# A Mamba-2 scan inside a two-block decoder kernel: the running sums of its steps go through DRAM once instead of being broadcast by TensorE for each group

## The chip, the cores and the metric

The kernel runs on one core of one Trainium2 chip. The metric is the device time of one launch in microseconds, the median of three runs: 2607.42 us (2606.34 to 2607.58).

## The reference, cut to what matters

The whole program is two transformer blocks on 256 tokens of width 2048: first a block with two layers of differential and latent attention, then a hybrid block in which a Mamba-2 scan and a dilated attention stand side by side, followed by an MLP. The change touches the scan only:

```
dt = softplus(dt_raw + dt_bias)                       # (256 tokens, 32 heads)
a_cs = cumsum(dt * a) within chunks of 128 tokens     # 2 chunks
decay_in[i, j] = exp(a_cs[i] - a_cs[j]) for j <= i    # 128 x 128 for each head and chunk
cb[i, j] = C_i . B_j                                  # for each of 8 groups of 4 heads
y_diag = (cb * decay_in) @ (x * dt)
y = y_diag + y_off + d_skip * x                       # y_off: what chunk 0 passes to chunk 1
y = rmsnorm_by_group(y * silu(z)) * ssm_norm_w
```

The kernel treats the two chunks as one run of 256 tokens: for each head it makes three blocks of 128 x 128 (keys of chunk 0 to queries of chunk 0, keys of chunk 0 to queries of chunk 1, keys of chunk 1 to queries of chunk 1), so that y_off is the second block.

## The kernel before

Nearly all of the time is dense projections. Every weight chunk (128 x 1024 f32, two k-tiles of a 512-wide unit) comes by a DMA of SP into a ring of four slots (`raw`), is rounded by ScalarE to `w_hi` (L850, `round_chunk`) and split by VectorE into `w_lo` = raw - w_hi (L1204, `split_chunk`), and TensorE then makes 12 or 24 products from it. Each engine's program is written out in order, with semaphores between them, so an engine that waits holds up all that is behind it. Work that is not dense is hung into the dense units as hooks, one slot to a chunk: in slot j of a unit ScalarE rounds and VectorE splits the chunk four places on, both only when TensorE has finished chunk j (`used`), and then each engine runs its hook of this slot.

The scan is hung into the four units `o_att` (the output projection of the dilated attention: 32 chunks, 32 slots). Its 8 groups of 4 heads have a slot for the scores and a later one for the rest, by `SCAN_AT`: (1, 5), (5, 8), (9, 12), (12, 15), (17, 21), (21, 24), (25, 28), (28, 31).

- Score slot of group g. TensorE (`scan_score`, L745) waits until VectorE has read the group before (`decayed`), makes C.B into PSUM `pa` bank 0 (L751, L752, semaphore `cb_made`), and then 8 products of one column of `dA`, broadcast, with the triangular matrix (L756, `rows_made`): they put the running sum of each head, as a row over the queries, on all 128 partitions of banks 1 and 2. An f32 product shows as two matmul records, so these are 128 records in all. VectorE masks C.B into `c_m` (L1620 to L1622), then makes 12 blocks `dec` = min(row - own sum, 0) (L1630; the row from PSUM, the own sum one number on each partition), `decayed`; ScalarE takes the exponential of all of it (L1114); VectorE multiplies by `c_m` (L1635), `masked`.
- Second slot. TensorE (`scan_apply`) waits for `masked` and for `scan_x` and makes y (L768 to L770, `scan_y`). VectorE adds it (L1606), gates it (L1612), ScalarE squares it (L890), VectorE scales the sum (L1254), GpSimd takes the power -1/2 (L1727), VectorE writes the normed y (L1616, `scan_out`).
- GpSimd makes the inputs of group g, x * dt and d_skip * x (L1765 and L1769, two products each, `scan_x`), when `scan_y` and `scan_out` of the group before are there: they use one buffer.

`dA` and the sums `acs` are made in the units `conv` ahead of `o_att`: `dt_sums` in slot 19 of their last 32, three products on TensorE (L718 to L720) and three small VectorE instructions (L1572 to L1574, `dt_sums_out`). `b_hi`, an array of 128 x 2048 f32, is idle between the first block and the MLP.

Of the kernel before, what the change touches and what calls it, by code (L numbers as in the profile page):

```python
# [7 lines left out]
F32 = mybir.dt.float32  # L8
F32R = mybir.dt.float32r
ALU = mybir.AluOpType  # L10
ACT = mybir.ActivationFunctionType

P = 128
D = 2048
S = 256
T = S // P
# [16 lines left out]
SH, SG, HPG, SN = 32, 8, 4, 128  # L33
# [92 lines left out]
def build(nc, x, layer_c, w_in, w_uq, w_ukv, w_out, rel_table, block_c, rows_c, w_in_2,  # L126
          w_out_2, w_up, w_down, c_ident, c_tri, c_mask, c_bucket, c_rope, out):
    with ExitStack() as ctx:
# [3 lines left out]
        def sem(name):  # L132
            return ctx.enter_context(nc.semaphore(name))

        pe, act, dve, pool, sp = nc.tensor, nc.scalar, nc.vector, nc.gpsimd, nc.sync
# [6 lines left out]
        b_hi = sb("b_hi", [P, 8, S], F32R)  # L142
# [3 lines left out]
        tri = sb("tri", [P, P])  # L146
        ones = sb("ones", [P, P])
# [9 lines left out]
        def cut(at, *shape):  # L157
            n = math.prod(shape)
            assert at + n <= ARENA, (at, n)
            ap = arena[:, at:at + n]  # L160
            if len(shape) == 2:
                return ap.rearrange("p (a b) -> p a b", b=shape[1])
            if len(shape) == 3:
                return ap.rearrange("p (a b c) -> p a b c", b=shape[1], c=shape[2])
            return ap

        def flat(ap):
            return ap.rearrange("p a s -> p (a s)")

        pg = ctx.enter_context(nc.psum_tensor("pg", [P, 2, 2, 512], F32))  # L170
        pa = ctx.enter_context(nc.psum_tensor("pa", [P, 4, 512], F32))
        bias_dram = nc.dram_tensor("bias_scratch", (P, DH, 512), F32, kind="Internal").ap()


# [27 lines left out]
        dt_turned, dt_step, dt_exp, dt_ready, dt_summed, dt_sums_out = (  # L202
            sem(n) for n in ("dt_turned", "dt_step", "dt_exp", "dt_ready", "dt_summed", "dt_sums_out"))
        xs_turned, xs_copied, z_gate = sem("xs_turned"), sem("xs_copied"), sem("z_gate")
        cb_made, rows_made, decayed, scan_exp, masked, scan_x, scan_y, y_made = (
            sem(n) for n in ("cb_made", "rows_made", "decayed", "scan_exp", "masked", "scan_x",
                             "scan_y", "y_made"))
        y_gated, y_squared, scan_out = sem("y_gated"), sem("y_squared"), sem("scan_out")
        hidden_r, hidden = sem("hidden_r"), sem("hidden")
# [32 lines left out]
        dt_f = cut(16896, S)  # L242
# [4 lines left out]
        dA = cut(A + 4 * n2, T, SH)  # L247
        acs = cut(A + 5 * n2, 3, SH)
        aneg = cut(A + 7 * n2, SH)
        xbc = cut(4 * 1024, 32, S)  # L250
        xs = cut(17 * 1024, T, D)
        G = 12 * 1024
        c_m = cut(G + 256, 3 * P)
        dec = cut(G + 1024, HPG, 3 * P)
        xdt = cut(G + 2560, T, HPG, HD)
# [16 lines left out]
        def turn_source(l):  # L272
# [5 lines left out]
                       ap=[[DH * 512 - 1, P], [512, DH], [1, S]])  # L278
# [92 lines left out]
        def pe_program():  # L371
# [116 lines left out]
            for h in range(DH):  # L488
                if h >= 4:
                    pe.wait_ge((bias_act, bias_dve)[h % 2], (h - 4) // 2 + 1)  # L490
                pe.matmul(pa[:, h % 4, :], table[0:33, h:h + 1].to_broadcast([33, P]), bucket[0:33, :],
                          start=True, stop=True).then_inc(bias_made, 1)
# [206 lines left out]
            for t in range(T):  # L699
                ins = pe.transpose(pa[:, 3, t * SH:(t + 1) * SH], dt_f[0:SH, t * P:(t + 1) * P],  # L700
                                   ident[0:SH, 0:SH])
# [14 lines left out]
            def dt_sums():  # L716
                pe.wait_ge(dt_ready, 1)
                pe.matmul(pa[:, 3, 0:SH], tri[:, :], dA[:, 0, :], start=True, stop=True)  # L718
                pe.matmul(pa[:, 3, SH:2 * SH], tri[:, :], dA[:, 1, :], start=True, stop=True)
                pe.matmul(pa[:, 3, 2 * SH:3 * SH], ones[:, :], dA[:, 0, :], start=True,  # L720
                          stop=True).then_inc(dt_summed, 1)

            att_tiles = [v2t[:, t, :] for t in range(T)]

# [20 lines left out]
            def scan_score(g):  # L745
                b_g, c_g = xbc[:, 16 + g, :], xbc[:, 24 + g, :]
                if g == 0:
                    pe.wait_ge(evac_a, OUT_A["conv", 7])
                if g:
                    pe.wait_ge(decayed, g)  # L750
                pe.matmul(pa[:, 0, 0:S], b_g[:, 0:P], c_g[:, 0:S], start=True, stop=True)  # L751
                pe.matmul(pa[:, 0, S:S + P], b_g[:, P:S], c_g[:, P:S], start=True, stop=True).then_inc(cb_made, 1)  # L752
                for r in range(HPG):
                    for t in range(T):
                        h = g * HPG + r
                        ins = pe.matmul(pa[:, 1 + r // 2, (r % 2) * S + t * P:(r % 2) * S + (t + 1) * P],  # L756
                                        dA[:, t, h:h + 1].to_broadcast([P, P]), tri[:, :],
                                        start=True, stop=True)
                ins.then_inc(rows_made, 1)

            def scan_apply(g):
                pe.wait_ge(masked, g + 1)
# [423 lines left out]
        def dve_program():  # L1186
# [382 lines left out]

            def dt_sums():  # L1570
                dve.wait_ge(dt_summed, 1)
                dve.tensor_copy(acs[:, 0, :], pa[:, 3, 0:SH])  # L1572
                step(dve.tensor_copy(acs[:, 2, :], pa[:, 3, SH:2 * SH]))
                dve.tensor_tensor(acs[:, 1, :], acs[:, 0, :], pa[:, 3, 2 * SH:3 * SH],  # L1574
                                  ALU.subtract).then_inc(dt_sums_out, 1)
# [26 lines left out]
            def scan_slot(slot):  # L1602
                for g, (score_at, apply_at) in enumerate(SCAN_AT):
                    if slot == apply_at:
                        dve.wait_ge(scan_y, g + 1)
                        dve.tensor_tensor(yb, yb, pa[:, 3, :].rearrange("p (t c) -> p t c", t=T),  # L1606
                                          ALU.add).then_inc(y_made, 1)
                        dve.wait_ge(y_made, g + 1)
                        if g == 0:
                            dve.wait_ge(z_gate, 1)  # L1610
                        zg = z[:, :, g * HPG * HD:(g + 1) * HPG * HD]
                        dve.tensor_tensor(yb, yb, zg, ALU.mult).then_inc(y_gated, 1)  # L1612
                        dve.wait_ge(y_squared, g + 1)
                        power(stat[:, 28:30], HPG * HD)
                        for t in range(T):
                            ins = dve.tensor_scalar(zg[:, t, :], yb[:, t, :], stat[:, 30 + t:31 + t], None, ALU.mult)  # L1616
                        ins.then_inc(scan_out, 1)
                    if slot == score_at:
                        dve.wait_ge(cb_made, g + 1)
                        dve.tensor_tensor(c_m[:, 0:P], pa[:, 0, 0:P], tri[:, :], ALU.mult)  # L1620
                        dve.tensor_copy(c_m[:, P:S], pa[:, 0, P:S])
                        dve.tensor_tensor(c_m[:, S:S + P], pa[:, 0, S:S + P], tri[:, :], ALU.mult)  # L1622
                        dve.wait_ge(rows_made, g + 1)
                        if g:
                            dve.wait_ge(scan_y, g)
                        for r in range(HPG):
                            h = g * HPG + r
                            for blk, t in ((0, 0), (1, 1), (2, 1)):
                                at = (r % 2) * S + t * P
                                ins = dve.tensor_scalar(dec[:, r, blk * P:(blk + 1) * P],  # L1630
                                                        pa[:, 1 + r // 2, at:at + P], acs[:, blk, h:h + 1], 0.0,
                                                        ALU.subtract, ALU.min)
                        ins.then_inc(decayed, 1)
                        dve.wait_ge(scan_exp, g + 1)
                        dve.tensor_tensor(dec, dec, c_m.unsqueeze(1).to_broadcast([P, HPG, 3 * P]),  # L1635
                                          ALU.mult).then_inc(masked, 1)
# [82 lines left out]
        def pool_program():  # L1719
# [31 lines left out]
                power(r1, ss2)  # L1751
            power(r2, ss2)

            for g in range(SG):
                if g:
                    pool.wait_ge(scan_y, g)
                    pool.wait_ge(scan_out, g)
                else:

                    pool.wait_ge(xs_copied, 8)  # L1760
                    pool.wait_ge(turned, TURN["att"] + UC)
                x_g = xs[:, :, g * HPG * HD:(g + 1) * HPG * HD].rearrange("p t (r c) -> p t r c", r=HPG)
                for t in range(T):
                    dt_g = dt[:, t, g * HPG:(g + 1) * HPG].unsqueeze(2).to_broadcast([P, HPG, HD])
                    pool.tensor_tensor(xdt[:, t, :, :], x_g[:, t, :, :], dt_g, ALU.mult)  # L1765
                for t in range(T):
                    ds_g = bc[:, B_DS + g * HPG:B_DS + (g + 1) * HPG].unsqueeze(2).to_broadcast([P, HPG, HD])
                    yt = yb[:, t, :].rearrange("p (r c) -> p r c", r=HPG)
                    ins = pool.tensor_tensor(yt, x_g[:, t, :, :], ds_g, ALU.mult)  # L1769
                ins.then_inc(scan_x, 1)  # L1770
                power(stat[:, 30:32], stat[:, 28:30])
# [98 lines left out]
```

## Time and profile before

| | us |
|---|---|
| median of 3 runs | 2607.42 |
| the profiled execution | 2607.32 |
| its span, first to last instruction | 2605.5 |
| TensorE busy | 2495.7 |
| VectorE busy | 1469.0 |
| ScalarE busy | 1142.5 |
| GpSimd busy | 50.2 |
| matmul records of L756 (128), busy | 17.2 |

The profile is of one execution. Times of a row are microseconds from the start of the span, durations of one instruction are nanoseconds where the heading says so. A row of the timeline merges equal neighbours: its duration is from the first start to the last end, and successive instructions overlap a little at their ends, so the distance between two is less than the duration of one. "Idle before" is time in which the engine had nothing running, with what ended it.

### The profile page before, as it was taken

Reading aid. Unit: us, or ns where it says so; the run is one execution under the profiler, and the core shown is the slowest. Engines: PE = TensorE matmul, PEld = TensorE weight load, DVE = VectorE, ACT = ScalarE, POOL = GpSimd, SP = SyncE. Lnnn points to the kernel's source line nnn. Section 1 sums busy time; section 2 is a strip of 40 time slices with the busy share of each in tenths; the row PEclk is TensorE's granted clock in tenths of the full one; section 3 lists DMA queues with packets and bytes.
Section 4 is the critical chain, followed back from the end, with each engine's and each line's share of the span. In section 5 each row is a group of like instructions: output and inputs, shape, how many; then the busy total and the mean of one; then the engine's idle time right before and its main releaser. Section 6 shows DMA issues by size and latency. Waiting matters only on the chain.

```text
span 2605.5 us, 36939 instructions
## 1 busy us (share of the span) xinstructions
PE 2495.7 (96%) x15360; PEld 2225.9 (85%) x15360; DVE 1469.0 (56%) x2210; ACT 1142.5 (44%) x1636; POOL 50.2 (2%) x75
## 2 busy tenths in 40 slices
PE   8999989899998998999999998999799999999997
PEld 6988877798887778998788998878799999989896
DVE  4445655544566555444455666775555556565555
ACT  4345544443454444333344334444444444444443
POOL 0000000000000000000000000210000000000000
PEclk9999989999999999999999999999899999999998
DMA  6665543456554444666654554335456666666663
GB/s 227 184 193 159 160 138 113 146 175 189 170 163 130 138 148 143 185 180 192 170 145 142 165 168 145 119 127 177 144 184 186 189 186 192 187 188 187 190 189 129
DMA packets 251315, 432.70 MB, mean 166 GB/s; under 512 B 27916, under 2 KB 53004, under 8 KB 250125
## 3 DMA queue, kind: packets, MB, share of 16 engines
q1 hardware_dynamic: 249216, 420.86, 53.6%
q0 software_dynamic: 832, 4.61, 0.5%
q10 hardware_dynamic: 1100, 4.88, 0.5%
q8 instruction: 121, 1.98, 0.3%
q14 instruction: 46, 0.37, 0.0%
HBM read 426.10 MB, written 4.19 MB: 165 GB/s over the span
## 4 chain that ended last, share of the span: by engine, by line
PE 59%; DVE 7%; ACT 2%; issue 1%; POOL 0%; ACTq 0%
PE pg L416 10%; PE pg L417 10%; PE pg L418 10%; PE pg L396 9%; PE pg L398 9%; PE pg L397 9%; DVE w_lo L1204 2%; DVE arena L1597 1%; DVE arena L1630 1%; ACT w_hi L850 1%; PE pa L450 1%; DVE arena L1588 0%; DVE arena L1635 0%; ACT arena L890 0%; ACT arena L1114 0%
## 5 line engine op out<-in xcount | busy, mean ns | idle before, releaser
L1204 DVE TENSOR_TENSOR w_lo<-raw,w_hi 128x1024 fp32r<-128x1024 f32 (+1 forms) x801 | 971.6, 1221 | 925.8 <-ACT w_hi L850 924.3
L850 ACT CAST w_hi<-raw 128x1024 fp32r<-128x1024 f32 (+1 forms) x801 | 830.7, 1044 | 1112.7 <-PE pg L418 549.7
L396 PE MATMUL pg<-a_hi,w_hi 128*128 128x256 f32 x2688 | 765.1, 285 | 7.0 <-DVE w_lo L1204 4.5
L398 PE MATMUL pg<-a_hi,w_lo 128*128 128x256 f32 x2688 | 761.0, 283 | 0.0
L397 PE MATMUL pg<-a_lo,w_hi 128*128 128x256 f32 x2688 | 760.9, 283 | 0.0
L396 PEld LDWEIGHTS pg<-a_hi,w_hi 128*128 128x128 f32 x2688 | 516.2, 192 | 9.2 <-DVE w_lo L1204 5.7
L397 PEld LDWEIGHTS pg<-a_lo,w_hi 128*128 128x128 f32 x2688 | 516.3, 192 | 0.5
L398 PEld LDWEIGHTS pg<-a_hi,w_lo 128*128 128x128 f32 x2688 | 516.1, 192 | 0.0
L416 PE MATMUL pg<-w_hi,a_hi 128*128 128x512 f32 x1200 | 481.2, 401 | 11.6 <-issue 4.5
L417 PE MATMUL pg<-w_lo,a_hi 128*128 128x512 f32 x1200 | 470.1, 392 | 0.0
L418 PE MATMUL pg<-w_hi,a_lo 128*128 128x512 f32 x1200 | 470.0, 392 | 0.0
L416 PEld LDWEIGHTS pg<-w_hi,a_hi 128*128 128x128 f32 x1200 | 227.3, 189 | 63.5 <-issue 10.0
L418 PEld LDWEIGHTS pg<-w_hi,a_lo 128*128 128x128 f32 x1200 | 226.8, 189 | 48.5
L417 PEld LDWEIGHTS pg<-w_lo,a_hi 128*128 128x128 f32 x1200 | 227.5, 190 | 44.7
L416 PE MATMUL pg<-w_hi,b_hi 128*128 128x512 f32 x640 | 254.0, 397 | 6.2 <-issue 6.2
L418 PE MATMUL pg<-w_hi,b_lo 128*128 128x512 f32 x640 | 250.6, 392 | 0.0
L417 PE MATMUL pg<-w_lo,b_hi 128*128 128x512 f32 x640 | 250.4, 391 | 0.0
L416 PEld LDWEIGHTS pg<-w_hi,b_hi 128*128 128x128 f32 x640 | 120.8, 189 | 36.1 <-issue 11.0
L418 PEld LDWEIGHTS pg<-w_hi,b_lo 128*128 128x128 f32 x640 | 120.7, 189 | 25.9
L417 PEld LDWEIGHTS pg<-w_lo,b_hi 128*128 128x128 f32 x640 | 121.0, 189 | 23.8
L899 ACT ACTIVATE arena<-arena,stat 128x128 f32<-128x128 f32 (+1 forms) x128 | 57.0, 446 | 104.5 <-DVE stat L1283 104.5
L1727 POOL TENSOR_TENSOR stat<-stat,minus_half 128x2 f32<-128x2 f32 (+1 forms) x33 | 23.7, 718 | 1778.0 <-DVE stat L1254 1778.0
(200 smaller groups left out, 1499.1 us busy)
## 6 DMA issues: line engine op xcount, KB each, us to landing
raw<-in_w_in SPq DMA_DIRECT2D x384, 512.0 KB
raw<-in_w_out SPq DMA_DIRECT2D x128, 512.0 KB
raw<-in_w_up SPq DMA_DIRECT2D x128, 512.0 KB
raw<-in_w_down SPq DMA_DIRECT2D x128, 512.0 KB
raw<-in_w_ukv SPq DMA_DIRECT2D x32, 256.0 KB
raw<-in_w_uq SPq DMA_DIRECT2D x24, 256.0 KB
arena<-in_rows_c POOLq DMA_DIRECT2D x3, 1024.0 KB, 6.4
xres<-in_x SPq DMA_DIRECT2D x2, 1024.0 KB, 7.2
```

The source lines that it names most:

```text
L396: pe.matmul(o, wh, ah, start=first, stop=False, skip_group_check=True)
L397: pe.matmul(o, wh, al, start=False, stop=False, skip_group_check=True)
L398: ins = pe.matmul(o, wl, ah, start=False, stop=final, skip_group_check=True)
L416: pe.matmul(o, ah, wh, start=k == 0, stop=False)
L417: pe.matmul(o, ah, wl, start=False, stop=False)
L418: ins = pe.matmul(o, al, wh, start=False, stop=k == chunks * KC - 1)
L450: ins = pe.matmul(o, tile, diags[:, scaled - 1 + t, :], start=True, stop=True)
L850: act.copy(w_hi[:, s, 0:size[c]], raw[:, s, 0:size[c]]).then_inc(rounded, 1)
L899: ins = act.activation(scores[:, mm, a:b], scores[:, mm, a:b], ACT.Exp, bias=neg[:, k:k + 1], accum_out=den[:, k:k + 1])
L1204: dve.tensor_tensor(w_lo[:, s, 0:size[c]], raw[:, s, 0:size[c]], w_hi[:, s, 0:size[c]].bitcast(F32), ALU.subtract).then_inc(split, 1)
L1597: ins = dve.scalar_tensor_tensor(dst, ps[f][:, 0:S - j], bc[:, tap:tap + 1], dst, ALU.mult, ALU.add)
L1630: ins = dve.tensor_scalar(dec[:, r, blk * P:(blk + 1) * P], pa[:, 1 + r // 2, at:at + P], acs[:, blk, h:h + 1], 0.0, ALU.subtract, ALU.min)
```

## The change

The sums are made once as rows too. In `dt_sums` TensorE makes two more products (`dA` as the stationary matrix, the triangular one moving), which give the running sums with the 32 heads on partitions and the tokens along the row; VectorE copies them to SBUF (`acs_f`, in the place of `dt_f`); GpSimd stores them to a DRAM scratch of 8 x 1024 f32 and, when that is done, loads the rows of group 0 and group 1 back with a partition step of zero, so that each of 128 partitions gets the same 4 KB (512 KB for a group), into two halves of `b_hi`. The load of group g + 1 is issued by GpSimd at the start of its round g, ahead of the four products. The 8 broadcast products of each group are gone; VectorE makes `dec` from the rows in SBUF; C.B alternates between PSUM banks 0 and 1, and TensorE waits for `decayed` of the group before the last one.

```diff
+        sums_dram = nc.dram_tensor("sums_scratch", (SG, HPG * S), F32, kind="Internal").ap()
...
+        acs_f = dt_f
+        rows = flat(b_hi[:, :, :]).bitcast(F32).rearrange("p (b r s) -> p b r s", b=2, r=HPG)
...
-                pe.matmul(pa[:, 3, 2 * SH:3 * SH], ones[:, :], dA[:, 0, :], start=True,
-                          stop=True).then_inc(dt_summed, 1)
+                pe.matmul(pa[:, 3, 2 * SH:3 * SH], ones[:, :], dA[:, 0, :], start=True, stop=True)
+                for t in range(T):
+                    ins = pe.matmul(pa[0:SH, 3, P + t * P:P + (t + 1) * P], dA[:, t, :], tri[:, :], start=True,
+                                    stop=True)
+                ins.then_inc(dt_summed, 1)
...
-                if g:
-                    pe.wait_ge(decayed, g)
-                pe.matmul(pa[:, 0, 0:S], b_g[:, 0:P], c_g[:, 0:S], start=True, stop=True)
-                pe.matmul(pa[:, 0, S:S + P], b_g[:, P:S], c_g[:, P:S], start=True, stop=True).then_inc(cb_made, 1)
-                for r in range(HPG):
-                    for t in range(T):
-                        h = g * HPG + r
-                        ins = pe.matmul(pa[:, 1 + r // 2, (r % 2) * S + t * P:(r % 2) * S + (t + 1) * P],
-                                        dA[:, t, h:h + 1].to_broadcast([P, P]), tri[:, :],
-                                        start=True, stop=True)
-                ins.then_inc(rows_made, 1)
+                if g >= 2:
+                    pe.wait_ge(decayed, g - 1)
+                pe.matmul(pa[:, g % 2, 0:S], b_g[:, 0:P], c_g[:, 0:S], start=True, stop=True)
+                pe.matmul(pa[:, g % 2, S:S + P], b_g[:, P:S], c_g[:, P:S], start=True,
+                          stop=True).then_inc(cb_made, 1)
...
+                dve.tensor_copy(acs_f[0:SH, :], pa[0:SH, 3, P:P + S])
                 dve.tensor_copy(acs[:, 0, :], pa[:, 3, 0:SH])
...
-                        dve.wait_ge(rows_made, g + 1)
+                        dve.wait_ge(rows_in[b], 16 * (g // 2 + 1))
...
                                 ins = dve.tensor_scalar(dec[:, r, blk * P:(blk + 1) * P],
-                                                        pa[:, 1 + r // 2, at:at + P], acs[:, blk, h:h + 1], 0.0,
+                                                        rows[:, b, r, t * P:(t + 1) * P], acs[:, blk, h:h + 1], 0.0,
                                                         ALU.subtract, ALU.min)
...
+            def load_rows(g):
+                src = bass.AP(tensor=sums_dram.tensor, offset=sums_dram.offset + g * HPG * S,
+                              ap=[[0, P], [S, HPG], [1, S]])
+                pool.dma_start(rows[:, g % 2, :, :], src).then_inc(rows_in[g % 2], 16)
+
+            pool.wait_ge(dt_sums_out, 1)
+            pool.dma_start(sums_dram.rearrange("g (r s) -> (g r) s", r=HPG), acs_f[0:SH, :]).then_inc(sums_out, 16)
+            pool.wait_ge(sums_out, 16)
+            for g in range(2):
+                load_rows(g)
+
             for g in range(SG):
                 if g:
                     pool.wait_ge(scan_y, g)
                     pool.wait_ge(scan_out, g)
+                    if g + 1 < SG:
+                        load_rows(g + 1)
```

## Rows read from the trace of the kernel before

**Rows 1.** The page, part 1: busy us (share) and instructions of each engine

```profile
PE 2495.7 (96%) x15360; PEld 2225.9 (85%) x15360; DVE 1469.0 (56%) x2210; ACT 1142.5 (44%) x1636; POOL 50.2 (2%) x75
```

**Rows 2.** The chain of waits, window 1600 to 1765 us, its shares by line

```profile
by line: DVE w_lo L1204 12.7%; DVE arena L1630 11.3%; PE pg L416 7.1%; PE pg L417 6.9%; PE pg L418 6.7%; DVE arena L1635 6.4%; ACT arena L1114 5.4%; ACT arena L890 4.0%; PE pa L756 3.1%; DVE arena L1597 3.0%; POOL stat L1727 3.0%; DVE arena
```

**Rows 3.** The timeline of TensorE: start, length, what, [idle before and its releaser]

```profile
1640.08 1.95 PE L756 MATMUL pa<-tri,arena 128*128 128x128 f32 x16
1641.78 0.48 PE L416 MATMUL pg<-w_hi,a_hi 128*128 128x512 f32 x1
...
1681.38 0.43 PE L768 MATMUL pa<-arena 128*128 128x64 f32 x2 [0.88 <-DVE arena L1635]
```

**Rows 4.** Waits of VectorE, 1620.4 to 1752.5 us: total us, times, longest

```profile
DVE arena L1635 <- ACT arena L1114: 12.4, 8, 1.6
DVE stat L1254 <- ACT arena L890: 7.8, 7, 1.1
DVE arena L1616 <- POOL stat L1727: 5.7, 7, 0.8
```

**Rows 5.** The timeline of VectorE: its waits in that stretch that TensorE set

```profile
1626.01 3.19 DVE L1630 TENSOR_SCALAR arena<-pa,arena 128x128 f32<-128x128 f32 x12 [0.51 <-PE pa L756]
...
1635.36 1.22 DVE L1204 TENSOR_TENSOR w_lo<-raw,w_hi 128x1024 fp32r<-128x1024 f32 x1 [0.58 <-ACT w_hi L850]
1638.08 1.22 DVE L1204 TENSOR_TENSOR w_lo<-raw,w_hi 128x1024 fp32r<-128x1024 f32 x1 [1.49 <-ACT w_hi L850]
1639.57 0.69 DVE L1606 TENSOR_TENSOR arena<-arena,pa 128x512 f32<-128x512 f32 x1 [0.27 <-PE pa L770]
...
1689.85 1.32 DVE L1204 TENSOR_TENSOR w_lo<-raw,w_hi 128x1024 fp32r<-128x1024 f32 x1 [0.49 <-ACT w_hi L850]
1692.57 1.23 DVE L1204 TENSOR_TENSOR w_lo<-raw,w_hi 128x1024 fp32r<-128x1024 f32 x1 [1.40 <-ACT w_hi L850]
...
1705.94 1.22 DVE L1204 TENSOR_TENSOR w_lo<-raw,w_hi 128x1024 fp32r<-128x1024 f32 x1 [1.49 <-ACT w_hi L850]
1707.43 0.69 DVE L1606 TENSOR_TENSOR arena<-arena,pa 128x512 f32<-128x512 f32 x1 [0.27 <-PE pa L770]
```

**Rows 6.** VectorE by line and shape: busy us, mean ns of one

```profile
L1630 DVE TENSOR_SCALAR arena<-pa,arena 128x128 f32<-128x128 f32 x96 | 25.5, 340 | 0.5 <-PE pa L756 0.5
...
L1710 DVE TENSOR_TENSOR arena<-arena 128x2048 f32<-128x2048 f32 x2 | 4.5, 2288 | 0.0
L1259 DVE TENSOR_SCALAR arena<-ident,stat 128x128 f32<-128x128 f32 x16 | 3.7, 284 | 4.8 <-POOL stat L1727 4.8
...
L1511 DVE TENSOR_SCALAR xres<-arena,stat 128x2048 f32<-128x2048 f32 x2 | 2.5, 1282 | 0.0
...
L1538 DVE COPY arena<-pg 32x256 f32<-32x256 f32 x1 | 0.4, 412 | 4.6 <-PE pg L435 4.6
```

**Rows 7.** The timeline of VectorE: a split after `dt_sums`, a long split, two blocks from SBUF

```profile
1571.66 1.23 DVE L1204 TENSOR_TENSOR w_lo<-raw,w_hi 128x1024 fp32r<-128x1024 f32 x1 [0.65 <-ACT w_hi L850]
...
1611.30 1.68 DVE L1204 TENSOR_TENSOR w_lo<-raw,w_hi 128x1024 fp32r<-128x1024 f32 x1 [1.48 <-ACT w_hi L850]
...
1862.24 0.51 DVE L1259 TENSOR_SCALAR arena<-ident,stat 128x128 f32<-128x128 f32 x2 [0.81 <-POOL stat L1727]
```

**Rows 8.** The timeline of GpSimd: products of the scan, a DMA issue

```profile
1610.71 1.18 POOL L1765 TENSOR_TENSOR arena<-arena 128x256 f32<-128x256 f32 x2 [614.27 <-PE pa L452]
...
1658.88 2.04 POOL L1765 TENSOR_TENSOR arena<-arena 128x256 f32<-128x256 f32 x2 [0.79 <-DVE arena L1616]
...
1756.92 0.60 POOL L1733 DMA_DIRECT2D arena<-in_rows_c  x1 [0.95 <-DVE arena L1616]
```

**Rows 9.** DMA issues by line: count, KB each, median us to landing

```profile
arena<-in_rows_c POOLq DMA_DIRECT2D x3, 1024.0 KB, 6.4
...
arena<-bias_scratch POOLq DMA_DIRECT2D x1, 1024.0 KB, 9.9
```

**Rows 10.** Stretches: us, busy of PE, PEld, DVE, ACT, POOL, clock, DMA share, GB/s

```profile
1684.00:1688.00 4.00, 4.00 (x13) 3.30 (x13) 2.19 (x4) 1.49 (x5) 0.58 (x1) 0.59 0.87 307
```

More of the change, by code:

```diff
@@ L204, in build @@
         xs_turned, xs_copied, z_gate = sem("xs_turned"), sem("xs_copied"), sem("z_gate")
-        cb_made, rows_made, decayed, scan_exp, masked, scan_x, scan_y, y_made = (
-            sem(n) for n in ("cb_made", "rows_made", "decayed", "scan_exp", "masked", "scan_x",
+        sums_out, rows_in = sem("sums_out"), [sem(f"rows_in{b}") for b in range(2)]
+        cb_made, decayed, scan_exp, masked, scan_x, scan_y, y_made = (
+            sem(n) for n in ("cb_made", "decayed", "scan_exp", "masked", "scan_x",
                              "scan_y", "y_made"))
@@ L1619, in scan_slot @@
                         dve.wait_ge(cb_made, g + 1)
-                        dve.tensor_tensor(c_m[:, 0:P], pa[:, 0, 0:P], tri[:, :], ALU.mult)
-                        dve.tensor_copy(c_m[:, P:S], pa[:, 0, P:S])
-                        dve.tensor_tensor(c_m[:, S:S + P], pa[:, 0, S:S + P], tri[:, :], ALU.mult)
-                        dve.wait_ge(rows_made, g + 1)
+                        b = g % 2
+                        dve.tensor_tensor(c_m[:, 0:P], pa[:, b, 0:P], tri[:, :], ALU.mult)
+                        dve.tensor_copy(c_m[:, P:S], pa[:, b, P:S])
+                        dve.tensor_tensor(c_m[:, S:S + P], pa[:, b, S:S + P], tri[:, :], ALU.mult)
+                        dve.wait_ge(rows_in[b], 16 * (g // 2 + 1))
                         if g:
@@ L1628, in scan_slot @@
                             for blk, t in ((0, 0), (1, 1), (2, 1)):
-                                at = (r % 2) * S + t * P
                                 ins = dve.tensor_scalar(dec[:, r, blk * P:(blk + 1) * P],
-                                                        pa[:, 1 + r // 2, at:at + P], acs[:, blk, h:h + 1], 0.0,
+                                                        rows[:, b, r, t * P:(t + 1) * P], acs[:, blk, h:h + 1], 0.0,
                                                         ALU.subtract, ALU.min)
```

## The prediction, made before the result was known

> **What bounds the kernel now.** I read the page's part 1 first: TensorE is busy 96% of the span, VectorE 56% [rows 1]. By that alone each microsecond of TensorE work that goes is a microsecond gained. But the share is a mean over stages, and the change touches one stage, the 32 slots of `o_att` between 1621 and 1752 us. So the second view is the chain of waits for that stretch: the reader is to see that it is led by VectorE's splits (L1204, 12.7%) and the decay blocks (L1630, 11.3%), and that the products to be removed (L756) hold 3.1% of 165 us, some 5 us [rows 2]. Busy TensorE and the end of the stage are not the same thing here.
>
> The third view is VectorE's waits in the stage. Three kinds are steps of the scan itself: for the exponential 12.4 us, for the squares 7.8, for GpSimd's power 5.7 [rows 4]. They have no TensorE in them and stay. What TensorE sets is in the timeline of VectorE: 0.51, then 0.58 + 1.49 + 0.27 before the first y add, 0.49 + 1.40 before slots 16 and 17, 1.49 + 0.27 before the fifth y add, 6.5 us in all [rows 5]. (A wait of L1204 for L850 counts here because ScalarE rounds a chunk only when TensorE has finished the one four places before.) In the rest of the stage VectorE has no gap that a faster TensorE could close, and TensorE waits for VectorE: 0.88 us at 1681.38 for the masked decay of group 3 [rows 3]. So the two queues are level, with VectorE in front for six groups of eight.
>
> **The change, part by part.** *Products removed.* One group's 16 records run from 1640.08 to 1641.78, 1.70 us; eight groups make 13.6 us of TensorE [rows 3]. What of it reaches the end? Before the first y add VectorE waits 0.58 + 1.49 + 0.27 for slots 4 and 5; these slots stand behind one group's products, so 1.7 us comes off. From there to slot 15 VectorE runs without such a wait: TensorE gets earlier and then waits longer for `masked`. The 0.49 + 1.40 before slots 16 and 17 stay, since TensorE starts that run from VectorE's own mask (the row at 1681.38) and no removed product lies between. The waits before the fifth y add stand behind group 4's products: 1.7 again. Sum: 3.4 us of 13.6; the other 10.2 turn into TensorE's waits.
>
> *Blocks from SBUF.* The twelve `dec` instructions take 3.19 us now, one 340 ns, so one follows the other after (3.19 - 0.34)/11 = 0.26 us [rows 5, 6]. The same operation and shape from SBUF (L1259) lasts 284 ns and two take 0.51, a distance of 0.23 [rows 6, 7]: twelve take 11 x 0.23 + 0.28 = 2.81, 0.38 less. Bounds: 0, if the distance does not shrink, and 12 x (0.340 - 0.284) = 0.67, if it shrinks as the duration does; I take 0.38, the row nearest in form. It counts in groups 1, 2, 3, 5, 6 and 7, where VectorE paces (0 and 4 are followed by a wait for TensorE): 6 x 0.38 = 2.3 us, bounds 0 and 4.0.
>
> *Two more products, a copy.* In `dt_sums` the two new products are four records of 128 columns, at 1.70/16 = 0.11 us each 0.4 us of TensorE, in units where VectorE waits for TensorE's last chunk: 0.4 on the path, bounds 0 and 0.5. The copy costs VectorE 412 ns by its like, a copy of 32 x 256 from PSUM (L1538) [rows 6]; behind `dt_sums` VectorE waits 0.65 us for ScalarE's next chunk [rows 7], which hides it; without that cover it would be 0.4.
>
> *DMAs.* The store and the first two loads start some 50 us ahead of their use. Each later load is issued after `scan_out` and used a group later, some 15 us on (the stage's 131 us over 8 groups are 16); 1024 KB of GpSimd's queue landed in 6.4 us and, from the DRAM scratch, in 9.9 [rows 9], and a load has half of that. Taken as hidden; no row shows 128 partitions reading one place, so the bound above is a landing later than 15 us (a rival below).
>
> *GpSimd's queue.* The issue takes 0.60 us [rows 8] and stands ahead of the four products that make `scan_x`, for which `scan_apply` waits. It has a cover: between `scan_out` and `masked` of the next group lie at least the blocks, 2.8 us, and the wait for the exponential, 12.4/8 = 1.55 [rows 4], while issue and products need 0.6 + 4 x 0.59 = 3.0 if nothing holds them up.
>
> *VectorE and GpSimd on SBUF.* This is the term that decides. GpSimd's two products take 1.18 us when nothing is beside them but 2.04 at 1658.88, where a split (L1204, both inputs in SBUF) runs beside them; and the split at 1611.30, which begins while such a product runs, takes 1.68 instead of 1.22 [rows 5, 7, 8]. So an instruction of VectorE with two streams from SBUF and a GpSimd product shut each other out, in either order, and VectorE then loses 0.46 us. The blocks read from PSUM now, and GpSimd's products, which fall beside them, run clean. After the change the blocks read SBUF, and at what I take for two streams: a `tensor_scalar` of 2048 elements (L1511) takes 1282 ns, where two inputs (L1710) take 2288, so it moves two elements at a time [rows 6]. GpSimd's four products of seven groups fall on these blocks, since both are released by the same `scan_out`. No row shows this pair side by side. Bounds: nothing, and all 28 products; one in each of groups 2, 4 and 6 already falls on a split, and of group 7, which has no DMA before it, one falls on the mask of C.B, so 24 x 0.46 = 11.0 us (14.2 with a product's full 0.59). I take two for a group, 14 x 0.46 = 6.4: the first starts behind the DMA issue, and a product that has to let a block go first slips into the wait for the exponential (VectorE idle).
>
> The Trainium skill, page "SBUF — State Buffer", section "Who interferes with whom", says that VectorE in a mode that uses both port pairs and GpSimd hold the shared pair for a whole instruction and that the other one blocks, and it counts `tensor_scalar` between SBUF operands among these modes. It speaks against the gain of this change, and the two rows with a split agree with it; by that rule the last term would lie at its upper part, some 8 to 11 us, and the sum at +3 to +6.
>
> *Sum.* -3.4 - 2.3 + 0.4 + 6.4 = +1.1 us on the profiled execution's own 2607.3 (its span of 2605.5 and 1.8 around it; the median of the runs is 2607.4, so no correction): 2608.4. TensorE idles more, and after its 0.88 us wait the granted clock stood at 0.59 in 1684 to 1688 [rows 10], so most of it was at the lower of the two levels, 1.2 GHz; where TensorE has one to two microseconds of slack in a group, such a stretch eats slack and no time.
>
> **The rivals.** (a) *No shutting out*: the blocks and the products share SBUF as a read from PSUM does. For it: no row shows the pair. Against it: the two splits. Time: -3.4 - 2.3 + 0.4 = -5.3, 2602.0; with the bound of 4.0 for the blocks 2600.3. (b) *TensorE paces throughout*, as its 96% suggests: the whole 13.6 come off, 2594. Against it: VectorE's gapless queue in six groups. (c) *Every product shuts out a block* (the other side): GpSimd takes its turn after each block, 24 turns of 0.46 to 0.59, +5.7 to +8.9, 2613 to 2616. It makes the kernel slower from the point at which a turn costs more than 5.3/24 = 0.22 us. If instead GpSimd always gives way, the 1.55 us of the exponential hold fewer than three of its four products; the rest ends behind the multiply and the splits after it, so `scan_x` comes after `masked`, and TensorE's apply, then VectorE's y add, wait for GpSimd: a new wait in the place of the removed work, of one to three products (0.6 to 1.8 us) a group, which over four to six groups is about the 6.4 of the forecast and lies in its range. (d) *The rows land late*, reading one place from 16 engines: from 15 us on each microsecond counts for six groups, 20 us would give 2637.
>
> **How the numbers follow.** About 0.2% (5.2 us) is what a measurement can tell from no change. Forecast (two turns a group, or GpSimd giving way, within 5 us of before) 0.53; (a) 0.20, of which 0.13 below -5.2; (b) 0.06; (c) 0.17, all above +5.2; (d) 0.04. Faster 0.19, same 0.60, slower 0.21. The range takes in (a) with its bound at the low end and (c) almost to its far end: 2600 to 2615.5; (b) and (d) are left out.
>
> **What would show it.** Right, if TensorE's wait before L768 grows from under 1 us to 1 to 4 us in groups 1, 2, 3, 5, 6 and 7; if the twelve blocks take about 3.7 us in these groups but 2.8 in group 0, where GpSimd is idle; and if the pairs of L1765 and L1769 take more than 1.18. If the blocks stay at 2.8 beside clean products, (a) holds; at 4.5 and more (c). Wrong altogether, if the y adds do not wait and TensorE runs through (b), or if L1630 waits for a DMA (d).

## The result, and the profile after

| | us | ratio to before, 95% interval |
|---|---|---|
| before, median of 6 runs | 2608.06 | |
| changed kernel, median of 6 runs | 2618.56 | 1.0041, 1.0028 to 1.0054 |
| its profiled execution | 2618.82 (span 2617.4) | |

The kernel became slower by 10.5 us. TensorE does what the change says: 124 matmul records fewer (128 removed, 4 added), and no instruction of VectorE waits for the rows. The page's part 1 answers to [rows 1]; TensorE is busy for 3.4 us more, with less to do.

```profile
PE 2499.1 (95%) x15236; PEld 2226.3 (85%) x15236; DVE 1472.3 (56%) x2211; ACT 1142.5 (44%) x1636; POOL 57.1 (2%) x84
```

The DMAs by line (count, KB each, median us to landing), to [rows 9]. A load of one group's rows lands in 4 us (median) and is used 17 us or more after its issue.

```profile
b_hi<-sums_scratch POOLq DMA_DIRECT2D x8, 512.0 KB, 4.0
```

The timeline of VectorE after the change, to [rows 5]. L1633 is the twelve blocks, L1609 the y add, L1206 the split.

```profile
1627.22 2.43 DVE L1633 TENSOR_SCALAR arena<-b_hi,arena 128x128 f32<-128x128 f32 x12
...
1644.20 4.27 DVE L1633 TENSOR_SCALAR arena<-b_hi,arena 128x128 f32<-128x128 f32 x12
...
1657.26 0.69 DVE L1609 TENSOR_TENSOR arena<-arena,pa 128x512 f32<-128x512 f32 x1 [1.48 <-PE pa L772]
...
1663.35 1.52 DVE L1206 TENSOR_TENSOR w_lo<-raw,w_hi 128x1024 fp32r<-128x1024 f32 x1 [1.95 <-ACT w_hi L852]
...
1665.39 2.76 DVE L1633 TENSOR_SCALAR arena<-b_hi,arena 128x128 f32<-128x128 f32 x12
```

And GpSimd beside the blocks of group 1, to [rows 8]: the load's issue, then two pairs of products.

```profile
1644.24 0.62 POOL L1760 DMA_DIRECT2D b_hi<-sums_scratch  x1 [1.19 <-DVE arena L1619]
1644.88 1.20 POOL L1782 TENSOR_TENSOR arena<-arena 128x256 f32<-128x256 f32 x2
1646.04 1.17 POOL L1786 TENSOR_TENSOR arena<-arena,bc 128x256 f32<-128x256 f32 x2
```

With GpSimd idle (group 0) twelve blocks take 2.43 us, against 3.19 from PSUM. Beside GpSimd's four products they take 4.27: 1.84 more, on average 0.46 for a product, which is what one product cost a split before the change. The products run clean at 1.20 and 1.17, so here it is VectorE that waits. Block by block, five of the twelve last 0.63 to 0.65 us and the other seven 0.27 (the row gives the shortest, the median and the longest in ns):

```profile
L1633 DVE TENSOR_SCALAR arena<-b_hi,arena x12: 273/274/651, 1644.2 to 1648.2; 128x128 f32<-128x128 f32 x12
```

The Trainium skill, page "SBUF — State Buffer", section "Who interferes with whom", counts `tensor_scalar` among the operations that can take the port pair which VectorE shares with GpSimd, and says that whoever issues first holds it for the whole instruction while the other one blocks. The blocks agree with it, 4.27 us instead of 2.43; that it is these ports, no run here shows.

TensorE's timeline of the same group, to [rows 3]: the wait for `masked`, the apply (L768 to L770 before, L770 to L772 after), the next chunk. First before the change, then after it.

```profile
1650.76 0.43 PE L768 MATMUL pa<-arena 128*128 128x64 f32 x2 [0.52 <-DVE arena L1635]
...
1653.46 0.48 PE L416 MATMUL pg<-w_hi,a_hi 128*128 128x512 f32 x1
```

```profile
1651.84 0.69 PE L770 MATMUL pa<-arena 128*128 128x64 f32 x2 [3.41 <-DVE arena L1638]
...
1656.98 0.77 PE L421 MATMUL pg<-w_hi,a_hi 128*128 128x512 f32 x1
1657.56 0.63 PE L422 MATMUL pg<-w_lo,a_hi 128*128 128x512 f32 x1
1657.98 0.63 PE L423 MATMUL pg<-w_hi,a_lo 128*128 128x512 f32 x1
...
1661.79 0.39 PE L423 MATMUL pg<-w_hi,a_lo 128*128 128x512 f32 x1
```

The stretch from 1648 to 1664 us (columns as in [rows 10]), before and after:

```profile
1648.00:1664.00 16.00, 15.48 (x89) 13.25 (x89) 12.66 (x26) 6.57 (x11) 3.88 (x5) 1.00 0.40 131
```

```profile
1648.00:1664.00 16.00, 12.59 (x48) 10.83 (x48) 9.04 (x14) 6.86 (x10) 2.75 (x5) 0.68 0.34 114
```

And after the change in steps of 4 us:

```profile
1648.00:1652.00 4.00, 0.59 (x3) 0.17 (x2) 2.45 (x5) 3.49 (x4) 0.00 (x0) 0.94 0.00 0
1652.00:1656.00 4.00, 4.00 (x20) 4.00 (x20) 3.79 (x4) 1.30 (x2) 0.00 (x0) 0.50 0.45 125
1656.00:1660.00 4.00, 4.00 (x13) 3.42 (x13) 1.55 (x3) 1.02 (x4) 0.00 (x0) 0.50 0.75 270
1660.00:1664.00 4.00, 4.00 (x16) 3.24 (x16) 1.26 (x3) 1.05 (x1) 2.75 (x5) 0.78 0.16 62
```

TensorE waits 3.41 us where it waited 0.52. Of the 2.9 us more, 1.7 answer to the products that are gone (1.70 us a group [rows 3]) and 1.1 to the longer blocks (4.27 against 3.18). The granted clock falls to 0.50 (1.2 GHz), and apply and chunk run at this level until 1661.4: the apply takes 5.1 us, from 1651.84 to 1656.98, instead of 2.7 (1650.76 to 1653.46), and the dense products follow each other at 0.43 us, where they need 0.23 when the clock is back. VectorE then waits itself: 1.48 us for the apply, 1.95 for the chunk. The waits of the stage (1618 to 1770 us; total, times, longest), first TensorE's for `masked` before the change:

```profile
PE pa L768 <- DVE arena L1635: 2.8, 4, 0.9
```

```profile
PE pa L770 <- DVE arena L1638: 12.6, 6, 3.8
...
DVE w_lo L1206 <- ACT w_hi L852: 9.5, 7, 2.1
...
DVE arena L1609 <- PE pa L772: 5.6, 6, 2.1
```

The account of the stage runs from VectorE's first split to the start of its last y add, before and after:

```profile
1622.55 2.36 DVE L1204 TENSOR_TENSOR w_lo<-raw,w_hi 128x1024 fp32r<-128x1024 f32 x2 [2.12 <-ACT w_hi L850]
...
1752.52 0.68 DVE L1606 TENSOR_TENSOR arena<-arena,pa 128x512 f32<-128x512 f32 x1
```

```profile
1624.35 2.36 DVE L1206 TENSOR_TENSOR w_lo<-raw,w_hi 128x1024 fp32r<-128x1024 f32 x2 [2.12 <-ACT w_hi L852]
...
1763.84 0.68 DVE L1609 TENSOR_TENSOR arena<-arena,pa 128x512 f32<-128x512 f32 x1
```

That is 129.97 us before and 139.49 after, 9.5 more. The 96 blocks are busy for 27.6 us where they were for 25.5: +2.1. Two splits of 1.5 instead of 1.2: +0.6. VectorE's waits that TensorE sets are 6.6 us before (the prediction's 6.5, and 0.15 at 1703.23 that it left out) and were to fall by 3.4; by the same sum over the timeline they are 13.0 after: +6.4. These make 9.1 of the 9.5. So what GpSimd's products take from the blocks (8.1 us in all) is for the most part paid for by their faster reading (8 x 0.75 = 6.0), and the greater part of the rise is a new wait for a slow TensorE. Whether the clock is its cause, the experiments had to show.

### The profile page after: what moved, and what is told of

Its sections match the earlier page's. It is cut to its first block, busy times and chain, and to the rows that moved or that the text cites. A ratio compares the mean times of both kernels' runs of the same rounds, so it can differ in the third digit from the quotient of the medians.

```text
span 2617.4 us, 36701 instructions
## 1 busy us (share of the span) xinstructions
PE 2499.1 (95%) x15236; PEld 2226.3 (85%) x15236; DVE 1472.3 (56%) x2211; ACT 1142.5 (44%) x1636; POOL 57.1 (2%) x84
## 4 chain that ended last, share of the span: by engine, by line
PE 60%; DVE 6%; ACT 1%; issue 1%; POOL 0%; ACTq 0%
PE pg L421 10%; PE pg L422 10%; PE pg L423 10%; PE pg L401 9%; PE pg L403 9%; PE pg L402 9%; DVE arena L1600 1%; DVE w_lo L1206 1%; DVE arena L1633 1%; PE pa L455 1%; ACT w_hi L852 1%; DVE arena L1591 0%; DVE arena L1638 0%; ACT arena L1116 0%; PE pa L770 0%
## 5 line engine op out<-in xcount | busy, mean ns | idle before, releaser
L1206 DVE TENSOR_TENSOR w_lo<-raw,w_hi 128x1024 fp32r<-128x1024 f32 (+1 forms) x801 | 972.1, 1222 | 929.0 <-ACT w_hi L852 927.5
```

The lines of the kernel that those rows point to most:

```text
L1206: dve.tensor_tensor(w_lo[:, s, 0:size[c]], raw[:, s, 0:size[c]], w_hi[:, s, 0:size[c]].bitcast(F32), ALU.subtract).then_inc(split, 1)
```

## The experiments

Two theories: *port alone* (GpSimd holds up VectorE, and that is the whole rise) and *port and clock* (the removed products and the longer blocks leave TensorE waits, its clock falls behind them, and VectorE then waits for it). Ratios are against the kernel before, run on the same chip.

### Idle work for TensorE

Broadcast products that nobody reads, ahead of TensorE's wait for `masked`. The diff is that of `fill_all`; `fill8` has 0, 8, 4, 8, 0, 8, 4, 8 of them by group.

```diff
+            def fill(g, n):
+                for i in range(n):
+                    r, t = i // T % HPG, i % T
+                    h = g * HPG + r
+                    pe.matmul(pa[:, 2, (i % 4) * P:(i % 4 + 1) * P], dA[:, t, h:h + 1].to_broadcast([P, P]),
+                              tri[:, :], start=True, stop=True)
             def scan_apply(g):
+                fill(g, (0, 17, 6, 17, 0, 17, 6, 17)[g])
                 pe.wait_ge(masked, g + 1)
```

> The changed kernel with idle work for TensorE: ahead of its wait for masked in scan_apply it makes 8 (groups 1, 3, 5, 7) or 4 (groups 2, 6) broadcast products into PSUM bank 2, which nobody reads, 1.7 or 0.9 us. Theory 'clock' (VectorE's longer blocks give TensorE waits of 3.4 us and more, its clock falls behind each, and VectorE then waits for the slow TensorE): half of the wait is filled, 1.7 us are left, fewer or shorter low-clock stretches, 2612 to 2616. Theory 'port alone' (all of +10.5 is VectorE held up by GpSimd, the clock only eats slack): 2618 as it is, since the idle work fits in the wait.

> As fill8, with 17 products in groups 1, 3, 5 and 7 and 6 in groups 2 and 6, so that the waits of 3.4 to 3.8 us are filled. 'Clock': the granted clock stays at 1.00 from 1630 to 1760, VectorE's waits for L772 and L852 go back to those of before, 2609 to 2612; the blocks stay at 4.27 us. 'Port alone': 2618.

Measured: `fill8` 2610.16 us, ratio 1.0006 (0.9997 to 1.0015); `fill_all` 2609.10, 1.0005 (0.9995 to 1.0014). Nothing but work that nobody uses was added, and 0.35% came back, some 9 us. `fill8` did better than the 2612 to 2616 expected. The same 16 us as above in `fill_all`:

```profile
1648.00:1664.00 16.00, 16.00 (x102) 14.34 (x101) 12.46 (x22) 6.75 (x10) 3.66 (x6) 1.00 0.41 133
```

Its blocks, and the y adds (busy us, mean ns of one | idle before):

```profile
L1641 DVE TENSOR_SCALAR arena<-b_hi,arena 128x128 f32<-128x128 f32 x96 | 29.9, 385 | 0.0
...
L1617 DVE TENSOR_TENSOR arena<-arena,pa 128x512 f32<-128x512 f32 x8 | 5.5, 683 | 0.5 <-PE pa L780 0.5
```

The clock stays at 1.00 and the y adds wait 0.5 us in all, as before the change, though the blocks are held up even more (29.9 us; with TensorE in time, groups 2 and 6 meet their products too). "Port alone" falls: the hold-up is there undiminished, and most of the rise is gone. In groups 2 and 6 the hold-up has another form: the products begin first, and one block waits 1.95 us, until the last product is through (group 2; GpSimd's two pairs run from 1661.15 to 1663.47).

```profile
L1641 DVE TENSOR_SCALAR arena<-b_hi,arena x12: 274/276/1947, 1661.6 to 1665.4; 128x128 f32<-128x128 f32 x12
```

### The products of GpSimd out

From group 1 on the four products (x times dt, x times d_skip) are left out; one tiny product gives their signal.

```diff
-                for t in range(T):
...
+                if g == 0:
+                    for t in range(T):
...
+                else:
+                    ins = pool.tensor_tensor(stat[:, 50:52], minus_half[:, 0:1].to_broadcast([P, 2]),
+                                             minus_half[:, 0:1].to_broadcast([P, 2]), ALU.mult)
                 ins.then_inc(scan_x, 1)
```

> The changed kernel without GpSimd's four products in groups 1 to 7 (one of two elements signals in their place; x * dt and d_skip * x of these groups are left out). The blocks should take 2.43 us in all groups. 'Port alone': VectorE gets back 8 us and all of the rise goes, 2600 to 2603. 'Clock': the 8 us of VectorE come back and TensorE's waits shrink by 1.8 us in the odd groups to 1.6 to 2.0, but the clock still falls behind some of them, 2603 to 2608.

Measured: 2607.43 us, 0.9994 (0.9984 to 1.0003). The blocks take 19.5 us in all, 8.1 less, as expected, so GpSimd's products are the whole of their hold-up. The load's issue stays beside the blocks, and none of them is longer for it. The stage's account gives 129.03 us, 10.5 less than in the changed kernel: the 8.1, then 0.6 of the two longer splits, and 1.8 of VectorE's waits for TensorE (13.0 to 11.2). TensorE's waits shrink (12.6 to 7.0), but they are still up to 1.9 us, and the clock still falls (0.79 on average):

```profile
PE pa L770 <- DVE arena L1638: 7.0, 4, 1.9
...
1648.00:1664.00 16.00, 14.42 (x63) 12.23 (x62) 11.93 (x26) 5.45 (x10) 1.52 (x3) 0.79 0.46 153
```

### The removal of the broadcast products by itself

```diff
-                                                        rows[:, b, r, t * P:(t + 1) * P], acs[:, blk, h:h + 1], 0.0,
+                                                        pa[:, 2, (r % 2 * 2 + t) * P:(r % 2 * 2 + t + 1) * P], acs[:, blk, h:h + 1], 0.0,
```

> The changed kernel with the blocks read from PSUM bank 2 (values left there by earlier work, so the decay is not the reference's), all else as it is, DMAs and GpSimd's products too. Blocks 3.18 us as before the change, products clean at 1.18. So it is the removal of the broadcast products alone, with the DMAs beside it. By my sum -3.4 + 0.4, 2605; 'clock': TensorE's waits grow by 1 to 2 us through the removed work alone and the clock falls behind them, 2607 to 2612.

Measured: 2610.53 us, 1.0008 (0.9999 to 1.0018). With blocks of 3.18 us and clean products, the removal of 13.6 us of TensorE's work gains nothing. TensorE's waits for `masked` alone go from 2.8 us to 10.0:

```profile
PE pa L770 <- DVE arena L1638: 10.0, 6, 2.7
```

Then the same with idle work (`fill` as above, 9, 7, 11 products, in bank 3 behind a wait for `y_made`): 54 products come back, where TensorE waits anyway.

> from_psum (blocks from stale PSUM, the decay is not the reference's) with idle work of 9, 7, 11 products ahead of the waits of groups 1 and 5, 2 and 6, 3 and 7. 'Clock': the removal alone is worth what the sum gave when the clock is held: -3.4 + 0.4 and the dip behind group 3 that the kernel before has too, 2603 to 2606. Rival (the removed products did not stand on the path even in groups 0 and 4): 2608 to 2611 as from_psum.

Measured: 2603.90 us, 0.9985 (0.9976 to 0.9995): 0.15% faster than before, 3.9 us (1.3 to 6.3), where the prediction's sum for this part is 3.4 less 0.4. The two, in 1648 to 1664, first without the idle work:

```profile
1648.00:1664.00 16.00, 16.00 (x70) 13.94 (x71) 11.08 (x25) 4.36 (x8) 4.68 (x6) 0.79 0.51 165
```

```profile
1648.00:1664.00 16.00, 15.68 (x90) 13.57 (x89) 12.67 (x26) 6.55 (x11) 3.66 (x6) 1.00 0.51 164
```

### Both causes out

The kernel of `noprod` with `fill` of 6, 3, 9 products.

> Both suspects out at once: no GpSimd products in groups 1 to 7 (left out, as in noprod) and idle work for TensorE ahead of its wait for masked (6, 3, 9 products in groups 1 and 5, 2 and 6, 3 and 7), so that blocks take 2.43 us and the clock stays up. If port and clock together are the whole difference, what is left is the saving that the change was to bring: -3.4 and the shorter blocks, six groups by 0.75, and 0.4 for dt_sums: -7.5, 2600 to 2602. If fill_all had its gain from something else, 2606 to 2607 as noprod.

Measured: 2598.82 us, 0.9964 (0.9951 to 0.9977), a little below the range of 2600 to 2602. By the stage's account (120.44 us, 9.5 less than before) VectorE's waits for TensorE are 3.5 us shorter and the blocks 6.0, those of groups 0 and 4 too. So the change held a saving of some 9 us without the products, and port and clock took it and as much again.

### What the DMAs cost

The kernel before with only what the change adds beside the scan.

```diff
+                for t in range(T):
+                    ins = pe.matmul(pa[0:SH, 3, P + t * P:P + (t + 1) * P], dA[:, t, :], tri[:, :], start=True,
+                                    stop=True)
...
+                dve.tensor_copy(acs_f[0:SH, :], pa[0:SH, 3, P:P + S])
                         dve.wait_ge(rows_made, g + 1)
+                        dve.wait_ge(rows_in[g % 2], 16 * (g // 2 + 1))
...
+            pool.dma_start(sums_dram.rearrange("g (r s) -> (g r) s", r=HPG), acs_f[0:SH, :]).then_inc(sums_out, 16)
+            pool.wait_ge(sums_out, 16)
+            for g in range(2):
+                load_rows(g)
...
+                    if g + 1 < SG:
+                        load_rows(g + 1)
```

> The kernel before, broadcast products and blocks from PSUM as they were, with what the change adds beside them: the two products and the copy in dt_sums, the store, the eight loads issued by GpSimd at the same places, and VectorE's wait for the rows, which nobody reads. The prediction holds the DMAs for hidden and dt_sums for 0.4 us: 2608 to 2609. If issue, landing or traffic cost something, it shows here alone: 2610 and more.

Measured: 2607.87 us, 0.9998 (0.9989 to 1.0008). Store, loads, issue and copy are hidden, or cost no more than 2 us.

### Idle work in the kernel before

The broadcast products are all there; two or four more go into the waits of TensorE, into a bank that VectorE has read.

```diff
             def scan_apply(g):
+                pe.wait_ge(decayed, g + 1)
+                fill(g, (0, 2, 0, 4, 0, 2, 0, 4)[g])
                 pe.wait_ge(masked, g + 1)
```

> The kernel before with idle work for TensorE alone: ahead of its wait for masked in groups 1 and 5 two more broadcast products (0.4 us), in groups 3 and 7 four (0.9 us), into bank 1 once VectorE has read it. Its waits of 0.5 and 0.9 us are filled. 'Clock': the stretch at 0.59 behind group 3 goes, 1.7 us of TensorE's time on the path, and part of the low clock at the end of the stage: ratio 0.9990 to 0.9995, 2605.5 to 2607. If moved_fill had its whole gain from the idle work and none from the change, it would be as fast as moved_fill, 2601.

Measured: 2607.67 us, 0.9997 (0.9987 to 1.0006). The stretch that stood at 0.59 [rows 10] is at 1.00.

```profile
1684.00:1688.00 4.00, 4.00 (x30) 3.77 (x31) 3.96 (x5) 0.84 (x1) 0.00 (x0) 1.00 0.41 139
```

The waits of 0.49 and 1.40 us before slots 16 and 17 [rows 5] have become one of 0.37:

```profile
1693.46 1.23 DVE L1213 TENSOR_TENSOR w_lo<-raw,w_hi 128x1024 fp32r<-128x1024 f32 x1 [0.37 <-ACT w_hi L859]
```

So in this profile the low stretch had cost VectorE 1.5 us in the kernel before already. The ratio is above the expected 0.9990 to 0.9995, with an interval that can't tell a gain of 1.7 us from none. What the run does tell is that idle work alone doesn't make the kernel of the next part fast.

### The products moved: a version that beats both

GpSimd computes one d_skip product after `scan_out`, beside the masking of C.B, which reads PSUM; it then waits for the blocks, computes the rest beside the exponential and issues the load last. `skip(g, t)` is the d_skip product of one half of the tokens; VectorE's wait for the second one is at the end of the cut. `moved_fill` adds `fill` of 8, 5, 10 products.

```diff
+                skip(g, 0)
+                if g:
+                    pool.wait_ge(decayed, g + 1)
                 for t in range(T):
...
                 ins.then_inc(scan_x, 1)
+                skip(g, 1).then_inc(skipped, 1)
+                if 1 <= g and g + 1 < SG:
+                    load_rows(g + 1)
...
                         dve.wait_ge(scan_y, g + 1)
+                        dve.wait_ge(skipped, g + 1)
```

> The changed kernel, complete, with GpSimd's products moved: after scan_out only the first d_skip product, which falls on the mask of C.B (from PSUM); the two x * dt products wait for decayed and run beside the exponential; then the second d_skip product, with a semaphore of its own to VectorE's y add, and the load. Blocks 2.4 to 3.0 us in all groups. 'Port and clock': VectorE gets back some 6 us, TensorE's waits stay at 1.5 to 2.5 and the clock falls behind some, as in noprod: 2608 to 2611. 'Port alone' (which fill_all has hurt): 2603.

> moved with idle work for TensorE ahead of the waits (8, 5, 10 products in groups 1 and 5, 2 and 6, 3 and 7). 'Port and clock': 2602 to 2605, below the kernel before.

Measured: `moved` 2608.26 us, 0.9999 (0.9990 to 1.0009), as fast as before and in its range; `moved_fill` 2600.84, 0.9972 (0.9961 to 0.9983), the fastest complete kernel here, 0.28% below before, 0.69% below the changed kernel, and 1 us below its range of 2602 to 2605. In `moved_fill` blocks and products of group 1 stand one behind the other, VectorE first:

```profile
1642.51 2.49 DVE L1643 TENSOR_SCALAR arena<-b_hi,arena 128x128 f32<-128x128 f32 x12
1646.56 1.89 DVE L1648 TENSOR_TENSOR arena<-arena 128x1536 f32<-128x1536 f32 x1 [1.56 <-ACT arena L1125]
```

```profile
1645.08 1.19 POOL L1796 TENSOR_TENSOR arena<-arena 128x256 f32<-128x256 f32 x2 [2.32 <-DVE arena L1643]
1646.22 0.62 POOL L1781 TENSOR_TENSOR arena<-arena,bc 128x256 f32<-128x256 f32 x1
```

The end of the first product still costs the blocks 0.06 us (2.49 instead of 2.43), and the last product meets the multiply, which takes 1.89 instead of 1.76.

### The two causes together

| ratio to before | clock left alone | clock held by idle work |
|---|---|---|
| products beside the blocks (the change) | 1.0041 | 1.0005 |
| products moved | 0.9999 | 0.9972 |
| products left out | 0.9994 | 0.9964 |
| blocks from PSUM | 1.0008 | 0.9985 |

Each row loses 0.23 to 0.36% by the clock (6 to 9 us). Between the first row and the third, each column loses 0.41 to 0.47% by the products (11 to 12 us); moving them gets back 0.33 to 0.42% of that. Each ratio has an interval of about 0.1% to either side, so the rows can't be told apart by what the clock costs them; as far as these intervals can tell, the two costs add up.

## Why the prediction was wrong

It forecast 2608.4, within 0.2% of before, and held 2600 to 2615.5; 2618.56 came. By its steps:

- *Products removed, -3.4 of 13.6.* Right, once the clock is held: `psum_fill` gives 3.9 us (1.3 to 6.3), with the 0.4 of `dt_sums` in it. In its profile VectorE waits 1.65 us less before the first y add and 1.91 less before the fifth, where the forecast had 1.7 and 1.7. That the rest turns into TensorE's waits stands in `from_psum`: 10.0 us where they were 2.8.
- *Blocks from SBUF.* Too small. The twelve take 2.43 us, a distance of (2.43 - 0.28)/11 = 0.20, not the 0.23 of the pair of L1259 [rows 7]; the saving is 0.75 a group, above the upper bound of 0.67. The pair was a poor measure of a row of twelve; why its distance is longer, no run shows.
- *`dt_sums` and DMAs.* Nothing speaks against them: `dmas_only` can't tell 0.4 us from nothing, between 1567 us and the start of the stage 0.4 us came on top in the profile after (1.4 late, then 1.8), and the loads land in 4.0 us.
- *VectorE and GpSimd on SBUF.* The mechanism was right, and so was 0.46 us for a product, as an average of four; the count was not. The forecast took 14 products (6.4 us) on the ground that one that has to let a block go first would slip into the wait for the exponential. None does: four products take 2.37 us beside twelve blocks, as if alone. With the clock held 10.4 us are lost (29.9 - 19.5), close to the 11.0 of rival (c)'s 24 turns of 0.46, though not by one block a turn everywhere (the 1.95 us above). In the changed kernel it is 8.1, because in groups 2 and 6 VectorE comes late to its blocks, after waiting for TensorE, and some products are through by then.
- *The clock.* This is the step that failed: "where TensorE has one to two microseconds of slack in a group, such a stretch eats slack and no time". The slack lies ahead of the wait and is used up by waiting. When the clock falls, `masked` is there and the apply behind it is what VectorE needs next: at 1.2 GHz it takes 5.1 us instead of 2.7, while the splits that cover it last 3.4 to 4.1 (two splits, an eviction and a split from 1651.70 to 1655.78, in group 1). The stretch goes on over the next chunk, and VectorE's split of that chunk waits too. Price in the changed kernel: 1.0041 to 1.0005, some 9 us. The rows held a sign of it: of the 0.49 and 1.40 us before slots 16 and 17, which the prediction let stay as they are, 1.5 us go in `before_fill`, where idle work is all that is added.

With the terms as measured and the clock held the sum comes out within the noise: -3.4 - 6 x 0.75 + 0.4 + 10.4 = +2.9 us, and `fill_all` lies 0.05% (1.3 us, interval -1.3 to 3.7) above before. The clock's 9 us on top make the measured rise. Of the rivals (c) named the right side, at 2613 to 2616. That it came so near is in part luck: its turns came, but faster blocks pay for most of them, and what makes up the difference is the clock, which it left out too. The section on what would show it was half right. TensorE's waits grew to between 1.2 and 3.8 us in four of the six groups. The blocks took 4.3 in groups 1, 3 and 5 and 2.8 to 3.6 in 2, 6 and 7 (3.7 was the forecast, "4.5 and more" was to mean (c)). The products beside the blocks did not lengthen; those beside a split did, as before the change (2.2 us a pair, 2.04 in [rows 8]).

Left open: what wait brings the clock down. In the kernel before it fell behind one of 0.88 us; in `fill_all` two of 1.1 us passed without, and in `fill8` four of 1.63 to 1.66. And the profiled execution after was already 1.4 us late at 1567 us, before any changed instruction; the runs of before scatter by 3.5 us, so this is not explained by the change.

## What to carry to other kernels

Work taken from an engine that waits for another one does not shorten the chain; and if the engine is TensorE, the longer wait may halve its clock just when the other engine comes to need it. Look at what stands right behind the wait: that is what the low clock lengthens, however much slack there was ahead of it. And before an operand is moved from PSUM to SBUF, look at what GpSimd does beside its reader: a free neighbour may become one that holds the reader up with every instruction, and putting the neighbour's work beside a wait or a PSUM reader (here the exponential and the mask of C.B) gives most of it back.

## What the runs showed of the hardware that was not expected

- GpSimd's products beside short instructions of VectorE run as if alone, 1.20 and 1.17 us a pair beside twelve blocks, and VectorE alone pays: 1.84 us for four. In groups 1, 3 and 5 of the changed kernel that falls on five blocks of 0.63 to 0.65 us instead of 0.27 (why on five, no run shows; the load's issue alone, in `noprod`, lengthens none); in groups 2 and 6 of `fill_all` one block waits 1.95 us across the products.
- Work whose result nobody reads can shorten a kernel: 0.36%, some 9 us, by 80 broadcast products in TensorE's waits (`fill_all` against the changed kernel).
- 128 partitions reading the same 4 KB of DRAM is no slow case: 512 KB landed in 4.0 us (median of eight loads), beside the stage's weight loads.
